# Causal attention in head-alternating units, roots of head squares from PSUM, and latent norms placed in the context's up projection

**Trace summary.** How to read it: one execution, slowest core, us unless ns; L and a number is a source line. 1 busy time by engine, 2 the same in 40 slices (tenths; PEclk the granted TensorE clock), 3 DMA queues, 4 the chain that set the end, 5 groups by cost and what they waited for, 6 DMA issues and landing times.

```text
span 4063.7 us, 59946 instructions
## 1 busy us (share of the span) xinstructions
PE 3838.5 (94%) x20126; PEld 3106.7 (76%) x20126; DVE 2195.1 (54%) x3168; ACT 1818.3 (45%) x3362; POOL 1683.6 (41%) x1322
## 2 busy tenths in 40 slices
PE   7998799999999988999999998999999988999999
PEld 6866588788878665887888776778878976667887
DVE  2468741477524787424775773743235777553224
ACT  3544544433335435444333533754444653564443
POOL 3401564555444015645555323035563144115564
PEclk9999799999999997999999999999999999999999
DMA  3210132355222111323553332123223532002222
GB/s 118 92 61 33 38 117 85 129 176 180 99 83 93 57 37 37 114 89 125 180 176 114 115 99 83 64 79 103 96 90 117 178 115 78 17 22 84 97 93 88
DMA packets 107752, 391.26 MB, mean 96 GB/s; under 512 B 11952, under 2 KB 12080, under 8 KB 107184
## 3 DMA queue, kind: packets, MB, share of 16 engines
q1 hardware_dynamic: 88704, 321.95, 24.0%
q10 hardware_dynamic: 16416, 57.62, 4.1%
q0 software_dynamic: 2448, 9.24, 0.6%
HBM read 386.67 MB, written 2.10 MB: 96 GB/s over the span
## 4 chain that ended last, share of the span: by engine, by line
PE 73%; issue 13%; DVE 6%; POOL 5%; ACT 3%; DMA 0%; ACTq 0%; DVEq 0%; POOLq 0%
PE ps L627 19%; PE ps L629 19%; PE ps L628 19%; PE ps L798 2%; PE ps L977 2%; PE ps L820 2%; POOL arena_parts L591 2%; POOL lines L391 1%; DVE rstd L1838 1%; POOL arena_parts L595 1%; PE ps L1624 1%; PE ps L743 1%; PE ps L744 1%; PE ps L745 1%; PE ps L810 1%
## 5 line engine op out<-in xcount | busy, mean ns | idle before, releaser
L628 PE MATMUL ps<-arena_parts 128*128 128x512 f32 (+1 forms) x3256 | 1220.0, 375 | 0.0
L591 POOL TENSOR_TENSOR arena_parts<-ring,arena_parts 128x512 fp32r<-128x512 f32 x490 | 645.8, 1318 | 1279.6 <-ACT arena_parts L568 1071.6
L627 PE MATMUL ps<-h_parts,arena_parts 128*128 128x512 f32 x2256 | 901.4, 400 | 18.7 <-issue 9.3
L629 PE MATMUL ps<-h_parts,arena_parts 128*128 128x512 f32 x2256 | 884.0, 392 | 0.0
L595 POOL TENSOR_TENSOR arena_parts<-ring,arena_parts 128x512 fp32r<-128x512 f32 x490 | 650.0, 1326 | 302.6 <-ACT arena_parts L577 301.8
L1423 DVE SCALAR_TENSOR_TENSOR conv<-ps,cols,conv 128x511 f32<-128x511 f32 (+3 forms) x536 | 377.8, 705 | 681.2 <-ACT conv L1436 475.5
L628 PEld LDWEIGHTS ps<-arena_parts 128*128 128x128 f32 x3256 | 620.8, 191 | 107.3 <-issue 3.1
L568 ACT ACTIVATE arena_parts<-ring 128x512 fp32r<-128x512 f32 x580 | 364.8, 629 | 712.5 <-PE ps L629 665.2
L577 ACT ACTIVATE arena_parts<-ring 128x512 fp32r<-128x512 f32 x580 | 363.8, 627 | 631.2 <-PE ps L629 604.9
L627 PEld LDWEIGHTS ps<-h_parts,arena_parts 128*128 128x128 f32 x2256 | 426.7, 189 | 125.3 <-issue 12.9
L629 PEld LDWEIGHTS ps<-h_parts,arena_parts 128*128 128x128 f32 x2256 | 426.8, 189 | 90.6
(11 more groups left out here) (283 smaller groups left out, 6468.7 us busy)
## 6 DMA issues: line engine op xcount, KB each, us to landing
ring<-in_stream SPq DMA_DIRECT2D x612, 512.0 KB, 3.3
ctx<-in_mod ACTq DMA_DIRECT2D x48, 512.0 KB, 3.2
sq<-in_mod ACTq DMA_DIRECT2D x48, 512.0 KB, 3.2
sq<-in_bias POOLq DMA_DIRECT2D x8, 512.0 KB, 4.5
conv<-in_bias POOLq DMA_DIRECT2D x8, 512.0 KB, 4.7
arena<-in_mem ACTq DMA_DIRECT2D x2, 1024.0 KB, 4.8
out_y<-x ACTq DMA_DIRECT2D x8, 256.0 KB, 2.7
x<-in_x SPq DMA_DIRECT2D x4, 256.0 KB, 4.8
```

Source lines behind the costliest of these rows:

```text
L591: eng.tensor_tensor(side_of(lin, i, c, 0, to), side_of(lin, i, c, 0, raw), side_of(lin, i, c, 0, top), ALU.subtract)\
L627: pe.matmul(out, w_h, x_h, start=start, stop=False)
L628: pe.matmul(out, w_h, x_r, start=False, stop=False)
L629: return pe.matmul(out, w_r, x_h, start=False, stop=stop)
```

**Timings so far.**

| what | before |
|---|---|
| time, median of 3 (range) | 4058.93 us (4057.78 to 4065.0) |
| profiled execution: its time; span | 4065.53 us; 4063.7 us |
| TensorE (PE) busy | 3838.5 us, 94% |
| VectorE (DVE) busy | 2195.1 us, 54% |
| ScalarE (ACT) busy | 1818.3 us, 45% |
| GpSimd (POOL) busy | 1683.6 us, 41% |
| chain that ended last | PE 73%, issue 13%, DVE 6%, POOL 5%, ACT 3% |
| mean granted TensorE clock | 0.972 |

**Reference program.**

```python
# first block, each layer: an SSD scan beside causal attention (16 heads, values 64 wide)
for i in range(s // Q_BLOCK):                       # Q_BLOCK = 128
    sc = (q_nope[:, q0:kend] . k_nope[:, :kend] + q_pe[:, q0:kend] . k_pe[:, :kend]) * scale
    pr = jax.nn.softmax(jnp.where(mask, sc, -jnp.inf), axis=-1)
    outs.append(jnp.einsum('bhqk,bkhd->bqhd', pr, v[:, :kend]))
...
# second block, each layer i: latents x, context ctx
h  = modulate(rmsnorm_2(x, g_attn[i]), sh1, sc1)
hc = modulate(rmsnorm_2(ctx, g_attn[i]), sh1c, sc1c)
q, k, v = attn_inputs(h, w_in, gq, gk, n_kv)        # each head of q and k: y * rsqrt(mean(y*y) + eps) * g
...
x = x + gt2 * conv_ffn(modulate(rmsnorm_2(x, g_ffn[i]), sh2, sc2), ...)
ctx = ctx + gt2c * conv_ffn(hc, ...)                # not in the last layer
```

**Modification.** Causal attention: the units alternate between the two heads, with block 0 of both first; scores have three PSUM banks instead of two, the weights and their transposes four slots each. VectorE normalises the weights before the transposes. The values are 64 wide, without ones, and the two heads' matmuls alternate, each writing its half of the partitions of one bank, which a copy empties once for each pair. The loops over pairs are written out.

Head squares: ScalarE takes the root straight from PSUM with scale and bias, into two buffers in turn; VectorE's pass over the sums is gone.

Latent norms of the last layer: squares, sums, root and splits run within the context's up projection, between chunks 0 and 27; the first seven passes of its loop are written out. The inverse is taken from a transposed sum and spread over PSUM. The context's sums of squares move into the first chunk of the next q projection.

```diff
         def mla_pe(pe, l):
...
+            def turn(un):
+                pe.wait_ge(S["mla_pn"], l * PAIRS * MLA_UNITS + un.u + 1)
+                if un.u >= 2:
+                    pe.wait_ge(S["pt_ready"], un.at - 1)
+                for kb in range(un.b + 1):
+                    kk = slice(kb * P, (kb + 1) * P)
+                    mm = pe.transpose(un.turned[:, kk], un.prob[:, kk], ident)
+                mm.then_inc(S["pt_done"], 1)
+            def values(un, un2):
+                pe.wait_ge(S["pt_ready"], un2.at + 1)
+                if un.b == 0:
+                    pe.wait_ge(S["v_evac"], un.pair + 1)
+                    wait(pe, "o_evac", 2 * un.pair)
+                for kb in range(un.b + 1):
+                    for v in (un, un2):
+                        mm = pe.matmul(ps[heads_of(v.a), 2, un.b * P:un.w], vT[:, un.par * QB + kb, 2 * v.a * VD:2 * v.a * VD + VD],
+                                       v.probT[:, kb * P:(kb + 1) * P], start=kb == 0, stop=kb == un.b)
+                mm.then_inc(S["pv_done"], 2)
+            for un in units[:3]:
+                scores(un)
+            for p in range(PAIRS):
+                q0, q1, k, v = mla_project(pe, l, p + 1, (p + 1) % 2)
+                fill = {0: q0, 1: q1, 3: k, 4: v} if p + 1 < PAIRS else {}
+                for n in range(MLA_UNITS):
+                    u = p * MLA_UNITS + n
+                    if n % 2 and u >= 3:
+                        values(units[u - 3], units[u - 2])
+                    if u + 3 < len(units):
+                        scores(units[u + 3])
+                    turn(units[u])
+                    if n in fill:
+                        fill[n]()
...
         def mla_dve(dve, l):
...
+            def normalise(un):
+                dve.wait_ge(S["p_done"], un.at + 1)
+                dve.reciprocal(inv_of[:, un.c], psum_of[:, un.c]).then_inc(S["mla_inv"], 1)
+                dve.wait_ge(S["mla_inv"], pn0 + un.u + 1)
+                dve.tensor_scalar(un.prob, un.prob, inv_of[:, un.c], None, ALU.mult).then_inc(S["mla_pn"], 1)
+            def out(p):
+                dve.wait_ge(S["pv_done"], U_MLA[l] + (p + 1) * MLA_UNITS)
+                dve.tensor_copy(h[:, p, :], ps[:, 2, :]).then_inc(S["o_evac"], 2)
+            for un in units:
+                p, n = divmod(un.u, MLA_UNITS)
+                if un.u >= 2:
+                    normalise(units[un.u - 2])
+                top(un)
...
         def qk_act(act, key, width, scaled):
...
-                act.wait_ge(S["qvar_ready"], q0 + m + 1)
-                act.activation(std[:, :width], var[:, :width], ACT.Sqrt).then_inc(S["qstd_ready"], 1)
+                act.wait_ge(S["qsq_mm"], q0 + m + 1)
+                if not (isinstance(i, int) and q0 + m < 2):
+                    act.wait_ge(S["qrstd_ready"], q0 + i * 4 + (j - 1))
+                act.activation(root_of[j % 2][:, :width], ps[:, 4 + j % 2, :width], ACT.Sqrt, bias=col(bias), scale=scale).then_inc(S["qstd_ready"], 1)
...
         def qk_dve(dve, key, width, dst, gain_of, then=None, half=None):
...
-                dve.wait_ge(S["qsq_mm"], q0 + m + 1)
-                dve.tensor_scalar(var[:, :width], ps[:, 4 + j % 2, :width], s, e, ALU.mult, ALU.add).then_inc(S["qvar_ready"], 1)
+                dve.wait_ge(S["lin_free"], L[key].chunk0 + m)
                 dve.wait_ge(S["qstd_ready"], q0 + m + 1)
-                dve.reciprocal(rstd[:, :width], std[:, :width]).then_inc(S["qrstd_ready"], 1)
+                dve.reciprocal(rstd[:, :width], root_of[j % 2][:, :width]).then_inc(S["qrstd_ready"], 1)
...
-                    linear_pe(pe, L["upc", l], pair_of(HCP, rest_of(rest_ctx)), CTX, n["fc"].split)
-                    down_pe(pe, ("downc", l), CTX, lambda half: [("std_ready", N2[1]["a"].i + 1)] if half else [],
-                            {9: lambda: norm_pe(pe, N2[1]["a"])})
-                    pe.wait_ge(S["lin_free"], L["downc", l].freed)
-                    norm_pe(pe, N2[1]["ac"])
+                    linear_pe(pe, L["upc", l], pair_of(HCP, rest_of(rest_ctx)), CTX, n["fc"].split, head=NEXT,
+                              hook=hooks(c9=lambda: norm_pe(pe, N2[1]["a"]), c11=lambda: spread_pe(pe, N2[1]["a"])))
+                    down_pe(pe, ("downc", l), CTX, lambda half: N2[1]["a"].ready(KD - 1) if half else [])
```

More of the change, by code:

```diff
@@ L128, in columns @@
             add((name, l), k)
-    for name, k in (("final_norm", KD), ("sink", HEADS), ("cond", 2 * KD), ("eps", 1), ("half_eps", 1), ("inv_freq", 1), ("q_sin", 1), ("k_sin", 1)):
+    for name, k in (("final_norm", KD), ("sink", HEADS), ("cond", 2 * KD), ("eps", 1), ("half_eps", 1), ("hd_eps", 1), ("inv_freq", 1), ("q_sin", 1), ("k_sin", 1)):
         add(name, k)
@@ L310, in wait, with repeat @@
                 eng.wait_ge(S[name] if isinstance(name, str) else name, value)
-        def repeat(eng, count, body, tail=False):
-            body(0)
+        def repeat(eng, count, body, tail=False, head=1):
+            for i in range(head if count > 2 else 1):
+                body(i)
             if count == 2:
@@ L317, in repeat @@
             elif count > 2:
-                with eng.Fori(1, count - tail) as i:
+                with eng.Fori(head, count - tail) as i:
                     body(i)
@@ L328, in build, with __init__ @@
         class Norm:
-            def __init__(self, n_chunks, width, features, exact=False, bank=4, pooled=False, tail=1, halves=True, turned=None, columns=1):
+            def __init__(self, n_chunks, width, features, exact=False, bank=4, pooled=False, tail=1, halves=True, turned=None, columns=1, slots=conv):
                 self.i = len(norms)
                 self.n, self.w, self.features, self.exact, self.bank = n_chunks, width, features, exact, bank
-                self.columns = columns
+                self.columns, self.slots = columns, slots
                 self.squares = 0 if not columns else n_chunks - 1 if pooled else n_chunks
@@ L479, in slot, with split_dve @@
         def slot(nm, k):
-            return conv[:, k % 4, :nm.w]
-        def split_dve(dve, nm, src, gain_of, high, rest, shift=None, moved=None, chunks=None, before=None):
+            return nm.slots[:, k % 4, :nm.w]
+        def split_dve(dve, nm, src, gain_of, high, rest, shift=None, moved=None, chunks=None, before=None, inverse=True):
             chunks = chunks or range(nm.n)
-            if 0 in chunks and nm.columns:
+            if 0 in chunks and nm.columns and inverse:
                 inverse_dve(dve, nm)
@@ L695, in hooks, with linear_each @@
             return hook
-        def linear_each(eng, lin, op, half=None, tail=False):
+        def linear_each(eng, lin, op, half=None, tail=False, head=1):
             u = steps(lin)
@@ L941, in build, with __init__, mla_units @@
         INV_SWA = INV_NA + PAIRS * NA_UNITS
[L943 to L960, removed]
+        class MlaUnit:
+            def __init__(self, l, p, n):
+                self.b, self.a, self.par = n // 2, n % 2, p % 2
+                self.u = p * MLA_UNITS + n
+                self.at = U_MLA[l] + self.u
+                self.head = l * MLA_HEADS + 2 * p + self.a
+                self.pair = l * PAIRS + p
+                self.w = (self.b + 1) * P
+                self.biased = B_MLA[l] + self.u + 1
+                self.scores = ps[:, 3 + self.u % 3, 0:self.w]
+                self.turned = ps[:, 6 + self.u % 2, 0:self.w]
+                self.prob = conv[:, self.u % 4, 0:self.w]
+                self.probT = quarters[:, self.u % 4, 0:self.w]
+                self.c = slice(self.u % 4, self.u % 4 + 1)
+        def mla_units(l):
+            return [MlaUnit(l, p, n) for p in range(PAIRS) for n in range(MLA_UNITS)]
         def mla_project(pe, l, p, par):
@@ L999, in mla_pe @@
         def mla_pe(pe, l):
-            A = mla_pass(l)
+            units = mla_units(l)
+            first = U_MLA[l]
             pe.wait_ge(S["normed"], N[l]["kv"].done)
@@ L1007, in mla_pe, with scores @@
             pe.wait_ge(S["dt_d"], 15 * (l + 1))
[L1008 to L1013, removed]
+            def scores(un):
+                wait(pe, "p_done", un.at - 2 if un.u >= 3 else first)
+                if un.b == 0:
+                    pe.wait_ge(S["q_evac"], un.head + 1)
+                    pe.wait_ge(S["k_evac"], un.pair + 1)
+                s = 2 * un.par + un.a
+                pe.matmul(un.scores, qT[:, s, un.b * P:un.w], kT[:, s, 0:un.w], start=True, stop=True).then_inc(S["sc_done"], 1)
@@ L1015, in mla_rope_dve @@
+            values(units[-2], units[-1])
         def mla_rope_dve(dve, l):
@@ L1030, in mla_dve, with evac_q @@
         def mla_dve(dve, l):
-            A = mla_pass(l)
-            def evac_q(p, par, a):
+            units = mla_units(l)
+            pn0 = l * PAIRS * MLA_UNITS
+            def evac_q(p, a):
                 dve.wait_ge(S["q_proj"], 2 * (l * PAIRS + p) + a + 1)
[L1036 to L1062, removed]
@@ L1063, in mla_dve, with top @@
```

(137 more changed lines are left out.)

64 lines of the change are left out of this document (25 added, 39 removed).

**Forecast.** TensorE was taken to bound causal attention, busy 158.2 of 165 us. Savings of 30 + 7 + 10 + 6 + 12 = 65 us from 4058.9 were put at 3992, with 2 us of clock 3990 us, range 3945 to 4030.

**Effect.** Faster: a run takes 1.8% less time than it did.

The changed kernel takes 3988.16 us (median; 3987.31 to 3993.37), the kernel before 4060.51 us beside it: ratio 0.9821, 95% interval 0.981 to 0.9833, 72 us less.

A forecast was written before the change was run, and what follows sets the result against it.

The forecast's parts named there:

- The values save 1.8 us a pair, 30 us: Causal attention: 64-wide values alternating between the halves save 1.8 us in each of 16 pairs, 30 us.
- Half of TensorE's small waits in attention go, 7 us: Causal attention: of 6.8 us of TensorE waits per layer half stay, saving 7 us.
- The eight reciprocals behind the last pair go, 10 us: End of causal attention: without eight reciprocals of the sums, 5 of 7 us idle TensorE per layer go, 10 us.
- Head squares, 6 us: Context's chunks: VectorE loses one pass per chunk and the wait for the root, saving 6 us.
- Latent norms, 12 us: 16 gained less 4 in the up projection: Around the context's down projection: 16 of 21 us idle TensorE go, less 4 for VectorE crowding the up projection.
- 2 us from a higher clock behind causal attention: Behind causal attention: the granted clock of 0.77 could rise, counted as 2 us.
- The other side: Causal attention: VectorE and ScalarE end to end make a pair 24.5 us instead of 20.6, kernel 4093 us; slower 0.03.

**Why the prediction came out right, and where its steps did not.**

The main cause of the 72 us is causal attention, and in it the values. With the attention of before put back alone the kernel took 4029.7 us against 3988.2, so 41.5 us are its part. Some 25 of these come from the eight pairs of heads in each of two layers (20.30 us a pair before, 18.73 after), and most of the rest from the ends of the two stages. What shortens a pair is the values: two heads, each 64 wide, write the two halves of the partitions of one bank, and neighbouring matmuls on different halves run together. Sixteen such instructions (two for a float32 matmul) take 1.02 us when the heads alternate; issued head by head they take 1.51, and the kernel 4000.1 us; head by head and with both heads on the same half they take 1.89, a pair of heads 20.89 us, and the kernel 4029.3 us. With both heads on one half a pair is 0.59 us longer than it was before the change. The Trainium skill's page "TensorEngine Tiling (Array Packing)", section "Overview", gives up to twice the speed for a small dimension of 64 or less, and its section "Tiling Modes" splits the array into two tiles of 128 by 64 for that; the trace agrees, with 1.85 times (1.89 over 1.02).

Step by step, as the prediction had it:

- *The values save 1.8 us a pair, 30 us.* Right in mechanism and near in size, with a cost left out: a pair's values went from 4.44 us to 2.79, 1.65 less, 26 us in all. But the scores right behind each group of 64-wide values take 0.2 us longer than other scores of the same width, four times a pair, and that takes 8 us back (0.5 us a pair).
- *Half of TensorE's small waits in attention go, 7 us.* It came out so, though the half had no reason given: TensorE's idle time fell from 6.8 of 165 us to 2.9 of 150 in the first layer, 3.9 less, some 8 in two layers. In a pair it was 0.40 us and is nothing. It is nothing with both heads on one half as well (TensorE busy for 21.20 of 21.20 us), so this gain does not hang on the halves.
- *The eight reciprocals behind the last pair go, 10 us.* Under-sized: of the 20.1 us that the first attention lost, eight pairs explain some 13, and some 7 lie at its end; 14 in the two layers. In the 20 us ahead of the scan's first state matmuls the granted clock also rose, from 0.91 to 1.00; how much of the 14 us that is was not separated.
- *Head squares, 6 us.* Mis-sized by a factor of three, the worst step. With the old roots put back the kernel took 4009.5 us, 21.4 more: 19 between the first and last inverses of the two layers and 5 in the sliding window (below), less some 2 elsewhere. The prediction named both gains, the pass that goes and the wait for the root, but read them from 50 us in which TensorE idled for 7.6. The context's narrow chunks go on behind that: over the 75 us from 2300 to 2375 TensorE idled for 10.6, and now for 2.4 of 69. VectorE had stood 0.48 us in every chunk, waiting for ScalarE to root what it had just scaled; without the scaling and the wait a narrow chunk fell from 4.29 to 3.59 us, 11 us in all. The last layer's wide chunks and rotations, which the prediction left out, gave 7 more (103.4 to 96.1 us).
- *Latent norms, 12 us: 16 gained less 4 in the up projection.* Right, and near in size: with the norm back in the down projection the kernel took 4003.8 us, 15.7 more, of which 11 lie between the latents' last update and the next layer's first inverse and 5 in the sliding window. The cost in the up projection was 5.9 us, where VectorE is busy for 19.75 of 20 us, so some 17 were gained.
- *2 us from a higher clock behind causal attention.* Hardly: counted from the scan's first state matmuls, the granted clock of three stretches of 20 us was 0.68, 0.72 and 0.79 in both layers; it is 0.72, 0.76 and 0.75 in the first and unchanged in the second, less than 1 us of full clock in all.
- *The other side, that VectorE and ScalarE work end to end because the weights are normalised before the transposes, 4093 us.* It did not happen: VectorE's load fell from 125.8 of 165 us to 97.0 of 150, as eight reciprocals of 0.96 us a pair gave way to passes of 0.29 to 0.75 us and inverses of 0.15, and the scores run three units ahead.

So 3990 us against 3988 is closer than the steps deserve, and that is luck: attention was put 5 us too high (47 against 41.5), the roots some 11 too low (6 against 19, less the 2 elsewhere), the norms about right. The sum itself slipped by 2 us: 4058.9 less 65 is 3993.9, and not 3992. The parts undone one by one add up to 78.6 us against 72.3. In the profiled executions with the roots and with the norms undone the sliding window takes 5 us longer each, at a lower granted clock; it does so too in the two executions in which the values alone were altered, so these 5 us cannot be put down to roots or norms.

**What to carry to other kernels.**

Where TensorE is full and results are 64 wide, write two independent ones to the two halves of the partitions and alternate them matmul by matmul; columns of ones that fill the other half cost about as much as a second head (eight 128-wide instructions took 0.89 us, sixteen alternating 64-wide ones 1.02). Price a step that is taken from a chain between two engines by the whole cycle of the engine that waits, its wait included, and over all the chunks that go through it, not over one stretch of them. And when parts are undone one by one and add up to more than the whole, look for a stretch that none of them touches, and see in the other runs whether it goes with any part before calling it an effect of two together.

**What the runs showed of the hardware that was not expected.**

- One change of half in a group of matmuls is worth some 0.4 us: eight in head order take 0.59 us, as when they alternate, against 1.02 on one half; sixteen in head order take 1.51, against 1.89 on one half, and only alternating brings them to 1.02.
- Scores right behind 64-wide values take 0.19 to 0.20 us longer than scores of the same width elsewhere: 0.84 us for 384 keys with the heads alternating, head by head and on one half alike. The cause was not isolated.
- The granted clock fell at the start of the sliding window's attention in one profiled execution (0.69 and 0.80 over 20 us, with the values head by head) and not in another (1.00 and 1.00, changed kernel), although TensorE's busy time in the 30 us ahead agreed within 0.04 us in each 10 and the clock there within 0.01. Between the two levels, 1.2 and 2.4 GHz, such a clock is a mean over a stretch. What made it fall was not isolated.
- The new normalising pass is not even. Over 240 to 360 us of the changed kernel (count, then busy us, mean ns, and idle time ahead):

```profile
L1073 DVE TENSOR_SCALAR conv<-conv,inv_of 128x256 f32<-128x256 f32 x13 | 6.9, 527 | 0.5
L1073 DVE TENSOR_SCALAR conv<-conv,inv_of 128x512 f32<-128x512 f32 x13 | 6.3, 486 | 0.5
...
L1077 DVE COPY h<-ps 128x512 f32<-128x512 f32 x7 | 4.8, 679 | 0.0
```

256 elements take 527 ns on average, more than 512, because the thirteen are of two kinds, told apart by when they start: seven take 0.35 us, and the six that start while GpSimd is in an instruction take 0.63 to 0.75 (the one from 269.76 us 0.75, with GpSimd busy from 269.32 to 270.36). 512 elements within SBUF, none of which starts beside GpSimd there, take 486 ns, against 679 for a copy from PSUM. The Trainium skill's page "VectorE: DVE Perf Modes", section "The perf-mode tier table (the rule you actually need)", puts float32 operations with one source at twice the speed within SBUF, for 2048 elements; for whole instructions of 512 elements the trace has 1.4 times.
